# Order and time of the weight loads at the start of the SSD stage

### Which function is being tuned?

```python
def hybrid_token_mixer(h, w_in, ...):
    proj = h @ w_in
    q, k, v, z, xbc, dt = jnp.split(proj, [o1, o2, o3, o4, o5], axis=-1)
    ...
    xbc = jax.nn.silu(causal_dwconv(xbc, conv_ssm_w, conv_ssm_b))
    xs, bm, cm = jnp.split(xbc, [D_SSM, D_SSM + SSM_GROUPS * SSM_STATE], axis=-1)
    dt = jax.nn.softplus((dt + dt_bias).astype(jnp.float32))
    a = -jnp.exp(a_log.astype(jnp.float32))
    y = ssd_chunked(xs * dt[..., None], dt * a, bm, cm)
    y = y + xs * d_skip.astype(jnp.float32)[:, None]
    y = y.reshape(bsz, seq, D_SSM) * jax.nn.silu(z.astype(jnp.float32))
```

### What does the change do?

The start of the SSD stage issues wdt and wx 0, 1 and 2 first. For the first sequence these four issues stand in the norm stage, after its eighth token tile, behind the adaLN matmuls that read the same SBUF space. The load of wz is cut into two transfers along the contraction dimension, each with a semaphore of its own, and both are issued at the third channel tile's head, ahead of wx 4. The first wa2 load moves to the ninth channel tile's head. TensorE's z step waits for both halves.

```diff
--- before.py
+++ after.py
@@ -475,7 +475,7 @@
     km_sum, km_done, gate_set, top_set, negm_set = (sig(n) for n in (
         "km_sum", "km_done", "gate_set", "top_set", "negm_set"))
     pt_sel, pt_used, den_rd = (sig(n) for n in ("pt_sel", "pt_used", "den_rd"))
-    d_wdt, d_wz, d_wx, d_scr, d_R = slots("d_wdt", 1), slots("d_wz", 1), slots("d_wx", 3), slots("d_scr", 1), slots("d_R", 2)
+    d_wdt, d_wz, d_wx, d_scr, d_R = slots("d_wdt", 1), slots("d_wz", 2), slots("d_wx", 3), slots("d_scr", 1), slots("d_R", 2)
     dt_v, dt_a, dt_p, spa, spv = (sig(n) for n in ("dt_v", "dt_a", "dt_p", "spa", "spv"))
     cv_head, cv_tail, cv_acc, cv_mac, cv_out, xd_set = (sig(n) for n in (
         "cv_head", "cv_tail", "cv_acc", "cv_mac", "cv_out", "xd_set"))
@@ -575,6 +575,7 @@
             elif kind == "z":
                 half = s[2]
                 e.wait_ge(*d_wz[0].at(b))
+                e.wait_ge(*d_wz[1].at(b))
                 u = PS.take("X", "z", b, c, half)
                 e.wait_ge(*u.empty)
                 for k in range(8):
@@ -1354,6 +1355,15 @@
             e.wait_ge(*d_y[4 + i].at(b - 1))
         e.ts(xn_a[i][:], xts[i][:], nstat[:, 2, t:t + 1], None, ALU.mult).then_inc(*xnormed.tick(b, 0, q4, i))
 
+    def ssd_weights(e, b):
+        e.dma(wdt[:], wdt_d).then_inc(*d_wdt[0].tick(b))
+        for n in range(3):
+            e.dma(wx[n][:], wx_d[n]).then_inc(*d_wx[n].tick(b, n))
+
+    def wz_issue(e, b):
+        for k in range(2):
+            e.dma(wz[:, 4 * k:4 * k + 4, :], wz_d[:, 4 * k:4 * k + 4, :]).then_inc(*d_wz[k].tick(b))
+
     def pool_ssd(e, b, minus):
         def ada_issue(c):
             if c:
@@ -1361,17 +1371,12 @@
             e.dma(wa2[:], wada_d[c // 4 + 2, :, :, (c % 4) * 256:(c % 4 + 1) * 256]).then_inc(*d_wa2[0].tick(c))
 
         def wx_issue(n):
-            if n < 48:
-                if n >= 3:
-                    e.wait_ge(*PS.of("xp", b, (n - 3) // 12, (n - 3) % 12).full)
+            if 3 <= n < 48:
+                e.wait_ge(*PS.of("xp", b, (n - 3) // 12, (n - 3) % 12).full)
                 e.dma(wx[n % 3][:], wx_d[n % 12]).then_inc(*d_wx[n % 3].tick(b, n))
 
-        e.dma(wdt[:], wdt_d).then_inc(*d_wdt[0].tick(b))
-        wx_issue(0)
-        wx_issue(1)
-        e.dma(wz[:], wz_d).then_inc(*d_wz[0].tick(b))
-        if b == 0:
-            ada_issue(0)
+        if b:
+            ssd_weights(e, b)
         e.memset(halo[:], 0.0).then_inc(*zeroed.tick("halo", b))
         for g in range(4):
             i = e.memset(da3[g][:], 0.0)
@@ -1404,6 +1409,10 @@
                 g, i = s[1:]
                 n = g * 12 + i
                 rw = raw[n % 2]
+                if n == 2:
+                    wz_issue(e, b)
+                if n == 8 and b == 0:
+                    ada_issue(0)
                 wx_issue(n + 2)
                 if n >= 2:
                     e.wait_ge(*cv_mac.at(b, n - 2, 3))
@@ -1704,6 +1713,9 @@
             if b == 0:
                 for t in range(16):
                     pool_norm(e, b, t)
+                    if t == 7:
+                        e.wait_ge(*PS.of("ada", 1).full)
+                        ssd_weights(e, b)
                 meet(e, count)
             pool_ssd(e, b, minus)
             meet(e, count)
```

### What did one profiled run look like?

One profiled execution on the slowest core, in us unless ns is written; L12 is line 12 of the kernel. 1 busy time (PEld: TensorE's weight loads), 2 busy tenths in 40 slices (PEclk: granted clock), 3 DMA queues, 4 the chain that ended last, 5 costly groups with the idle time before them and its releaser, 6 DMA issues.

```text
span 3373.4 us, 54469 instructions; the slowest of 8 cores (3336.0 to 3373.4 us)
## 1 busy us (share of the span) xinstructions
PE 2703.6 (80%) x14856; PEld 1338.1 (40%) x14856; DVE 1630.3 (48%) x2662; ACT 1809.3 (54%) x3114; POOL 1333.6 (40%) x2447
## 2 busy tenths in 40 slices
PE   2467777888888798898776767698887897999999
PEld 2233333444444343343432333344444453444443
DVE  0376662323322275664745777423333225584754
ACT  3465552577664463553626666447676545373543
POOL 3456652011127633344534566501111574232332
PEclk9799888999989899998887998899998997888888
DMA  7434333011125274574623222201110616473552
GB/s 151 67 45 60 56 47 58 17 33 44 30 44 117 54 121 90 99 149 92 139 50 61 38 37 36 48 7 35 39 35 17 132 51 103 79 131 80 103 105 53
DMA packets 95062, 232.13 MB, mean 69 GB/s; under 512 B 10032, under 2 KB 30672, under 8 KB 94256
## 3 DMA queue, kind: packets, MB, share of 16 engines
q0 software_dynamic: 68832, 158.42, 29.4%
q1 hardware_dynamic: 25936, 70.23, 6.7%
HBM read 369.83 MB, written 17.19 MB: 115 GB/s over the span
## 4 chain that ended last, share of the span: by engine, by line
PE 32%; DVE 18%; ACT 18%; issue 16%; POOL 11%; DMA 3%; ACTq 1%; DVEq 1%; POOLq 1%; SPq 0%
PE ps L114 27%; DVE ag L139 6%; ACT PT L124 4%; ACT ag L124 4%; DVE acc L139 3%; PE ps L117 2%; POOL x L127 2%; POOL tb L127 2%; PE ps L121 2%; ACT rawf L124 2%; DVE yv L127 2%; ACT lnv L124 2%; DVE av L139 2%; DMA wa<-w_ada 1%; POOL xn L136 1%
## 5 line engine op out<-in xcount | busy, mean ns | idle before, releaser
L114 PE MATMUL ps<-hT,wup 128*128 128x512 bf16 x2816 | 690.5, 412 | 46.5 <-DMA wup<-w_up 25.5
L114 PEld LDWEIGHTS ps<-hT,wup 128*128 128x128 bf16 x2816 | 291.8, 104 | 442.8 <-issue 278.7
L124 ACT ACTIVATE PT<-ps 128x512 bf16<-128x512 f32 (+3 forms) x640 | 338.7, 529 | 146.4 <-PE ps L114 75.6
L114 PE MATMUL ps<-wdn,actT 128*128 128x512 bf16 x1408 | 348.7, 415 | 32.1 <-DVE actT L127 32.1
L124 ACT ACTIVATE rawf<-ps 128x512 f32<-128x512 f32 x352 | 193.7, 587 | 300.6 <-POOL rawf L143 265.6
L139 DVE SCALAR_TENSOR_TENSOR ag<-rawf,pfm_sb,ag 128x512 f32<-128x512 f32 x352 | 266.1, 756 | 160.1 <-ACT ag L124 141.4
L158 POOL TENSOR_SCALAR_AFFINE_SELECT PT<-PT 128x128 bf16<-128x128 bf16 x256 | 74.7, 292 | 643.9 <-ACT PT L124 643.9
L117 PE MATMUL ps<-vtok,PT 128*128 128x129 bf16 x2176 | 232.1, 225 | 75.0 <-DVE y L135 54.3
L114 PE MATMUL ps<-hT,wx 128*128 128x512 bf16 x768 | 209.3, 422 | 88.9 <-ACT raw L124 66.7
L139 DVE SCALAR_TENSOR_TENSOR av<-rawf,pfm_sb,av 128x512 f32<-128x512 f32 x352 | 264.0, 750 | 18.6 <-DVE av L139 0.5
L143 POOL COPY fhalo<-rawf 128x2 f32<-128x2 f32 x352 | 109.2, 314 | 407.8 <-ACT rawf L124 407.8
(11 more groups left out here) (182 smaller groups left out, 4859.3 us busy)
## 6 DMA issues: line engine op xcount, KB each, us to landing
wup<-w_up POOLq DMA_DIRECT2D x176, 512.0 KB, 5.6
wx<-w_xbc POOLq DMA_DIRECT2D x96, 256.0 KB, 4.0
xt<-x SPq DMA_DIRECT2D x32, 512.0 KB, 4.9
wof<-w_out SPq DMA_DIRECT2D x64, 256.0 KB, 2.6
x<-x SPq DMA_DIRECT2D x32, 512.0 KB, 3.7
y<-x SPq DMA_DIRECT2D x32, 512.0 KB, 2.7
wdn<-w_down POOLq DMA_DIRECT2D x4, 2816.0 KB, 40.7
wa<-w_ada POOLq DMA_DIRECT2D x16, 512.0 KB, 6.2
```

Of the source, the lines that this page charges most:

```text
L114: return NO_INST if self.h is None else self.h.matmul(out, lhsT=lhsT, rhs=rhs, start=start, stop=stop)
L124: return NO_INST if self.h is None else self.h.activation(out=out, in_=in_, func=func, **kw)
```

### How fast was the old version?

| | before |
|---|---|
| median of 3 runs | 3421.71 us |
| lowest, highest | 3369.25, 3497.02 us |
| profiled execution: time | 3374.98 us |
| profiled execution: span of the slowest core (core 3) | 3373.4 us |
| TensorE busy | 2703.6 us (80%) |
| ScalarE busy | 1809.3 us (54%) |
| VectorE busy | 1630.3 us (48%) |
| GpSimd busy | 1333.6 us (40%) |
| granted TensorE clock, die 0 / die 1 | 0.894 / 0.912 |

### What did the forecast say?

The prediction took the SSD stage's first conv channel tiles to be bound by a late weight. It summed 10 to 11 us in the first sequence and about 0 in the second to about 11 us (0.3%): 3408 us, range 3360 to 3460.

### Faster or slower?

Run time stayed within half a per cent, down by 0.35%.

| | before | after |
|---|---|---|
| median of 18 runs each | 3367.61 us | 3343.11 us |
| lowest, highest | 3349.72, 3497.02 us | 3339.55, 3473.51 us |
| ratio, with its 95% interval | | 0.9965 [0.9954, 0.9976] |
| span of the slowest core in the profile | 3373.4 us | 3339.6 us |
| granted TensorE clock, die 0 / die 1 | 0.894 / 0.912 | 0.916 / 0.917 |

The ratio says 0.35% faster, about 11.7 us (3343.11 / 0.9965 - 3343.11), between 8.0 and 15.4 us. The two medians lie 24.5 us apart and the two profiled spans 34.

A forecast was written before the change was run, and what follows sets the result against it.

The forecast's parts named there:

- the first term: Whole kernel: the starting time of 3421.71 us, median of three runs before, from which the gain was taken.
- First sequence, start: SSD stage start: weights fetched during the norm remove the w_dt wait and DMA issues ahead of GpSimd's clears, about 3 us.
- The queue: First sequence: third conv weight lands 18.32 us after issue because it queues behind z's 2 MB; TensorE waits 16.0 us.
- First sequence, what sets the fifth tile: Conv tiles: third and fourth run at once; fifth weight, behind z's, lands at about 133 to 135, matmuls end about 137.
- Its size: First sequence, fifth channel tile: 10 to 11 us won, against 148.47 on the chain before.
- The four issues in the norm: Norm stage: they fall, by estimate, where GpSimd waits for TensorE's transposes, and cost nothing.
- Second sequence: Conv tiles: fifth weight's matmuls end near 1803 against 1803.89 before; about 0, between 3 us won and 4 lost.
- The way to the slower side that was named: Split z transfer holds the fifth weight, norm loads delay x tiles: gain and 10 us more lost, 3432 us.

### Why the forecast of the difference came near and that of the level did not

**What made it faster.** The third conv weight no longer queues behind the 2 MB of z's weights and the 0.5 MB of the first adaLN weight. Before, in the first sequence, it was issued at 111.29 us and landed 18.32 us later, and that DMA stood in the chain of work that ended last; afterwards the fifth channel tile comes 36.8 us behind the first w_dt matmul, not 42.3. With only the load order changed and nothing fetched in the norm, that was 36.6 us and the kernel took 0.9975 of the time before; that is the larger half, 5.9 us at the fifth tile. The smaller is the fetch in the norm, which moves the first w_dt matmul from 104.3 to 100.9 us; with the fetch alone and the old order, the fifth tile came 4.4 us earlier and the ratio was 0.9978. Both together gave 8.9 us at the fifth tile, and 11.7 us (8.0 to 15.4) by the ratio. The means of the runs fit the trace: against 3350.8 us before, 3344.8 with the order alone (6.0 faster), 3346.4 with the fetch alone (4.4) and 3342.8 with both (8.0).

How much of the order's part is z's and how much the adaLN weight's was not tried. GpSimd's timeline before, core 3, and the time from the adaLN weight's issue to its landing:

```profile
102.92 0.55 POOL L162 DMA_DIRECT2D wz<-w_z  x1
103.44 0.92 POOL L162 DMA_DIRECT2D wa<-w_ada  x1
...
DMA to landing us min/median/max: 24.6/24.6/24.6
```

z's load landed at 123.1 us (20.2 us after its issue), the adaLN weight at 128.0, the third conv weight at 129.6. So the last 5 us or so of the 18.32 passed after z's load was in, while the adaLN weight was landing. In the second sequence, where no adaLN weight is loaded there, the same conv weight landed 9.7 us after its issue. The change moves the adaLN weight too, to the ninth channel tile, and that move may be a good part of the gain.

The Trainium skill, "DMA: Bandwidth & Descriptors", section "Queues, rings and completion order", states that on each DMA engine descriptors are consumed in ring order. The trace agrees: the loads landed in the order of their issues, and a 256 KB conv weight, which takes 4.0 us from issue to landing at the median, took 18.32 us behind these two.

**The level: wrong.** The forecast was 3408 us in a range from 3360 to 3460; 3343.11 was measured. The step that failed is the first term: the gain was taken off 3421.71, the median of three runs of the kernel before. Over 18 runs that kernel's median is 3367.61 us, so that term holds 54 of the 65 us by which the forecast was too high, about five times the effect. (3421.71 less the 11 us that the forecast adds up to is 3410.7, not 3408; 2.7 us have no source.) The lowest of the three runs, 3369.25 us, would still have been too high, and so would the profiled execution, 3374.98. What had the level was the die of that execution with the higher clock. Cores before:

```profile
core 3: 3373.4 us, clock 0.894
...
core 5: 3349.8 us, clock 0.912
```

Core 5 is the slowest of cores 4 to 7. Its 3349.8 us less 11 is 3339, within 5 us of the 3343.11 measured.

**The difference: near, with two steps missed.** The forecast was 11 us, 0.3%; the ratio gives 0.35%, 11.7 us, and the means of the runs 8.0 to 8.5 us.

- First sequence, start: 3 us forecast, 3.4 measured (104.3 to 100.9).
- The queue. The forecast had the third conv weight wait behind z's 2 MB alone; it waited behind the adaLN weight as well, as said above. The sum was not hurt, since the change moves both.
- First sequence, what sets the fifth tile. The forecast was that the third and fourth channel tiles run at once, that the fifth conv weight becomes the late one, and that its matmuls, ending at 137 us, set the new time of the fifth tile, for a gain of 10 to 11 us with the start. This step missed, and the number came near because two paths nearly tie. The fourth weight was waited for too (3.12 us on core 3). The fifth was late, landing at 129.8 us on core 3, with 12.6 us of waiting and its matmuls ending at 133.6, but the tile's activation came only at 136.08, behind ScalarE's and VectorE's work: 7.1 us from one channel tile to the next (121.86 to 128.97 to 136.08). With z's weights fetched in the norm too, that wait vanished, and the fifth tile came 36.6 us behind the start against 36.8. On five of eight cores the offset with the change is 36.5 to 36.6 us; on the other three, where the fifth weight landed latest, it is 37.0 to 37.8.
- Its size. The fifth tile gained 12.4 us on the core that the forecast was read from (148.47 to 136.08) and 8.9 in the mean. Core 3, on the die with the lower clock, had waited 16.0 us for the third weight, cores 4 to 7 13.1 to 14.9, so one core's chain overstated the mean.
- The four issues in the norm: nil forecast; 2.24 us of issues with 2.63 us of waiting left behind them.
- Second sequence: nil forecast; from the first w_dt matmul to the fifth tile 36.64 us before and after, on core 4, with the wait for conv weights grown from 6.8 to 12.8 us. The wait of 6.8 us was not in the chain, so it could neither be won nor lost.
- The way to the slower side that was named, loads that delay the x tiles of the norm, did not come with 0.8 MB there. It does come with z's 2 MB more: the last x tile was waited for 10.13 us, the stage began at 104.1 us, and the ratio went back to 0.9983.

The Trainium skill, "DMA: Bandwidth & Descriptors", section "Issuing engines are not separate DMA queues", says that transfers of different issuing engines run on the same 16 DMA engines and interleave. The trace agrees: the x tiles are issued by SyncE, the weights by GpSimd, and z's load delayed them.

**Open.** Beyond the run-up, cores of one execution differ: 502.5 to 502.7 us for the stage on four cores of the change, 505.4 to 509.7 on the others, with the fifth tile at the same offset on most. Cores 3 and 4 are alike up to the 18th tile; the 19th comes 21.6 us behind it on core 3 and 24.2 on core 4. In between (240 to 245 us) the granted clock shows 1.00 on core 3 and 0.66 on core 4, so part of the stretch at the lower level of 1.2 GHz, where both had shown 0.96 from 200 to 240 us. That would fit, but nothing was run on it. The split of z's load into two, and the later first adaLN weight, were not tried by themselves. The split has nothing to act on as the code stands: z's first step waits for both halves, and its first matmul comes at 154 us on core 4, 21 us after a weight issued behind z had landed.

### What carries over to other kernels?

Put a small load that is needed next ahead of large ones that are needed later on the same queue; here that was worth about 6 us, and in the run-up it did not matter whether the largest followed at once or 13 us later. List every load ahead of the late one with its landing, not only the largest. A wait in the list of waits is a gain only if the chain of work contains it: 16 us on TensorE paid, the 12.6 us that came in their place were free. Before forecasting an absolute time for a small change, check the starting level against the cores of the die with the higher clock; a median of three can be off by more than the change.

### What did the runs show of the hardware that was not expected?

Loads fetched early are not free just because the issuing engine is idle: 0.8 MB in the norm delayed nothing, while z's 2 MB, issued four token tiles later, held the last x tile for 10.13 us and cost 3.2 us at the stage's start. GpSimd's own issues take time as well, 0.5 to 0.6 us each and 0.9 the adaLN weight's, but what they cost is not shown. With z's two and the adaLN load put ahead of its clears, the second channel tile's activation came 13.9 us behind the first w_dt matmul, against 12.7 with the change; with z's two alone ahead of them it came at 11.9, earlier and not later.
